# State products of both 64-token chunks of a tile in one PSUM bank, scaled in one operation

### What does this kernel compute?

```python
def step(S, xs):
    q_i, k_i, u_i, w_i, gc_i, qk_i = xs
    v_new = u_i - w_i @ S
    o = (q_i * jnp.exp(gc_i)[..., None]) @ S + qk_i @ v_new
    g_last = gc_i[..., -1:]
    S = S * jnp.exp(g_last)[..., None] + jnp.einsum('bhck,bhcv->bhkv', k_i * jnp.exp(g_last - gc_i)[..., None], v_new)
    return S, o
```

### What was edited?

The O step stands once in a tile, in the slot of the old O1. It takes one bank. For each chunk (`part`), four matmuls with 64 columns of q (the tokens of the chunk) as weights multiply the state that this chunk starts from (Sbf[part]) and write rows 0 to 63 or 64 to 127 of the bank. DVE scales all 128 rows in one operation, with one wait on PE. Nothing stands in the slot of the old O0. The list of steps is 27 long in a period, so the banks of all later steps shift, and the room of the half-slot of the old O0 goes from 4 to 5 in the deal of the attention pieces.

```diff
--- before.py
+++ after.py
@@ -899,10 +899,10 @@
     SCHED, NTILES = nsa_schedule()
     HEAD_STEPS = [["D"], [], ["K"], [], ["KQ"], [], ["XT"], [], ["X0", "Y0"], [], ["X1", "Y1", "M0"]]
     BACK_STEPS = [[], ["X2", "Y2", "M1"], [], ["X3", "Y3", "M2"], [], ["X4", "M3"], [], ["M4", "T"], [], ["W"], []]
-    SCAN_STEPS = [["V0"], ["O0"], ["D0"], [], ["V1"], ["O1"], ["D1"], ["OQ"], [], [], []]
+    SCAN_STEPS = [["V0"], [], ["D0"], [], ["V1"], ["O"], ["D1"], ["OQ"], [], [], []]
     NPERIOD = NT + 2
     REC_READ = {"D": (r_act, "abs"), "K": (r_dve, "Xi"), "KQ": (r_dve, "qkT"), "T": (r_dve, "kdd"), "XT": (r_dve, "Mi"), "W": (r_act, "wTn"),
-                "V0": (r_act, "vnew0"), "V1": (r_act, "vnew1"), "O0": (r_dve, "osb0"), "O1": (r_dve, "osb1"), "D0": (r_dve, "S0"),
+                "V0": (r_act, "vnew0"), "V1": (r_act, "vnew1"), "O": (r_dve, "osb"), "D0": (r_dve, "S0"),
                 "D1": (r_dve, "S1"), "OQ": (r_dve, "ofin"), "OT": (r_dve, "mix")}
     for l in range(5):
         REC_READ[f"X{l}"] = (r_act, f"X{l}")
@@ -1382,10 +1382,13 @@
                 m_ = mm(e, ps[b][:, h4(h)], wTn[:, h, :], Sbf[jc][:, h, :], False, True)
             m_.then_inc(*r_pe.up((f"V{jc}", s, i)))
             yield
-            b = rec_take(e, s, f"O{jc}", i)
-            for h in range(4):
-                m_ = mm(e, ps[b][:, h4(h)], gq[:, h, tsl], Sbf[jc][:, h, :], True, True)
-            m_.then_inc(*r_pe.up((f"O{jc}", s, i)))
+            if jc:
+                b = rec_take(e, s, "O", i)
+                for part in range(2):
+                    half = slice(part * 64, (part + 1) * 64)
+                    for h in range(4):
+                        m_ = mm(e, ps[b][half, h4(h)], gq[:, h, i * 128 + part * 64:i * 128 + part * 64 + 64], Sbf[part][:, h, :], True, True)
+                m_.then_inc(*r_pe.up(("O", s, i)))
             yield
             b = rec_take(e, s, f"D{jc}", i)
             r_act.wait_ge(e, (f"vnew{jc}", s, i))
@@ -1427,13 +1430,12 @@
             stt(e, zT[:, :, tsl], t4v(psb[rec_bank("OT", i)]), gng[:, 0:1], zT[:, :, tsl], ALU.mult, ALU.mult).then_inc(*r_dve.up(("mix", s, i)))
 
         for jc in range(2):
-            rows = slice(jc * 64, (jc + 1) * 64)
-            yield
-            r_pe.wait_ge(e, (f"O{jc}", s, i))
-            if i:
-                r_dve.wait_ge(e, ("ofin", s, i - 1))
-            tt(e, osb[rows, :, :], ps[rec_bank(f"O{jc}", i)][rows, :].rearrange("p (a b) -> p a b", a=4),
-               of_tile(eg_all, i)[rows, :].unsqueeze(2).to_broadcast([64, 4, 128]), ALU.mult).then_inc(*r_dve.up((f"osb{jc}", s, i)))
+            yield
+            if jc:
+                r_pe.wait_ge(e, ("O", s, i))
+                if i:
+                    r_dve.wait_ge(e, ("ofin", s, i - 1))
+                tt(e, osb[:], v4(rec_bank("O", i)), b4(of_tile(eg_all, i)), ALU.mult).then_inc(*r_dve.up(("osb", s, i)))
             yield
             r_pe.wait_ge(e, (f"D{jc}", s, i))
             r_pool.wait_ge(e, (f"Stmp{jc}", s, i))
@@ -1444,7 +1446,7 @@
                     mix(i - 1)
                 yield
         r_pe.wait_ge(e, ("OQ", s, i))
-        r_dve.wait_ge(e, ("osb1", s, i))
+        r_dve.wait_ge(e, ("osb", s, i))
         if i:
             r_pool.wait_ge(e, ("onb", s, i - 1))
         tt(e, ofin[:], v4(rec_bank("OQ", i)), osb[:], ALU.add).then_inc(*r_dve.up(("ofin", s, i)))
```

### Where does the old version spend its time?

One profiled execution on the slowest core, in us unless ns is written; L12 is line 12 of the kernel. 1 busy time (PEld: TensorE's weight loads), 2 busy tenths in 40 slices (PEclk: granted clock), 3 DMA queues, 4 the chain that ended last, 5 costly groups with the idle time before them and its releaser, 6 DMA issues.

```text
span 2676.4 us, 53127 instructions; the slowest of 8 cores (2658.3 to 2676.4 us)
## 1 busy us (share of the span) xinstructions
PE 2279.4 (85%) x17716; PEld 1295.3 (48%) x17716; DVE 1427.0 (53%) x2761; ACT 1315.7 (49%) x2751; POOL 673.2 (25%) x943
## 2 busy tenths in 40 slices
PE   3989678787879999999959896777778799999997
PEld 2644356565654444444425443565556544444443
DVE  5758677777656212211267686777676562122122
ACT  3868467777873111211147774677778631112111
POOL 3001135545540120010030111454555402200100
PEclk9989889998999999999979897899989899999999
DMA  7112000000008774352261110000000177734422
GB/s 167 64 17 32 1 6 6 6 6 6 10 6 263 123 116 97 103 79 48 102 163 48 21 29 1 6 6 6 6 6 10 40 256 118 118 87 103 79 55 87
DMA packets 65688, 167.52 MB, mean 63 GB/s; under 512 B 8976, under 2 KB 9104, under 8 KB 64656
## 3 DMA queue, kind: packets, MB, share of 16 engines
q0 software_dynamic: 40176, 77.85, 18.7%
q1 hardware_dynamic: 25248, 86.27, 9.4%
HBM read 208.37 MB, written 33.55 MB: 90 GB/s over the span
## 4 chain that ended last, share of the span: by engine, by line
PE 63%; DVE 15%; issue 9%; ACT 8%; DMA 2%; POOL 2%; DVEq 1%; ACTq 0%; SPq 0%; POOLq 0%
PE ps L400 61%; DVE s_gacc L414 4%; ACT s_PT L403 2%; DMA s_oxt<-x 1%; ACT s_gacc L403 1%; DVE s_sm L406 1%; DVE s_Sst L406 1%; ACT s_gxbuf L403 1%; DVE s_gM L406 1%; DVEq L59 1%; DMA s_gn_xt<-x 1%; DVE s_impsum L406 1%; ACT s_gq L403 1%; DVE s_selb L411 1%; ACT s_gX L403 1%
## 5 line engine op out<-in xcount | busy, mean ns | idle before, releaser
L403 ACT ACTIVATE s_PT<-ps 128x512 bf16<-128x512 f32 (+3 forms) x1152 | 520.7, 507 | 207.0 <-PE ps L400 197.9
L400 PE MATMUL ps<-s_hT,s_fwgu 128*128 128x512 bf16 x2816 | 612.4, 381 | 4.2 <-DVE s_hT L406 4.2
L400 PEld LDWEIGHTS ps<-s_hT,s_fwgu 128*128 128x128 bf16 x2816 | 276.4, 98 | 339.4 <-issue 10.0
L406 DVE TENSOR_TENSOR s_factT<-ps,s_fsgt 128x512 bf16<-128x512 f32 x176 | 121.7, 692 | 486.7 <-PE ps L400 479.3
L400 PE MATMUL ps<-s_QK 96*128 96x512 bf16 (+3 forms) x1088 | 367.7, 349 | 15.3 <-ACT s_PT L403 11.1
L403 ACT ACTIVATE s_fsgt<-ps 128x512 bf16<-128x512 f32 x176 | 105.1, 597 | 485.0 <-PE ps L400 485.0
L400 PE MATMUL ps<-s_Vtok,s_PT 128*128 128x65 bf16 x3296 | 285.7, 198 | 24.4 <-DVE s_onsa L406 18.3
L400 PE MATMUL ps<-s_fwd,s_factT 128*128 128x512 bf16 x1408 | 304.5, 379 | 0.0
L400 PEld LDWEIGHTS ps<-s_Vtok,s_PT 128*128 128x128 bf16 x3296 | 221.0, 101 | 125.4 <-issue 51.6
L414 DVE SCALAR_TENSOR_TENSOR s_gacc<-s_gxbuf,s_convw,s_gacc 128x512 f32<-128x512 f32 x288 | 213.9, 750 | 55.5 <-ACT s_gacc L403 27.8
L400 PE MATMUL ps<-s_hT,s_gwb 128*128 128x512 bf16 x1024 | 238.0, 383 | 6.0 <-DVE s_nbeta L410 6.0
(11 more groups left out here) (219 smaller groups left out, 3667.8 us busy)
## 6 DMA issues: line engine op xcount, KB each, us to landing
s_fwgu<-wg POOLq DMA_DIRECT2D x88, 256.0 KB, 4.1
s_fwgu<-wu POOLq DMA_DIRECT2D x88, 256.0 KB, 5.0
s_gn_xt<-x SPq DMA_DIRECT2D x32, 512.0 KB, 4.4
s_oxt<-x SPq DMA_DIRECT2D x32, 512.0 KB, 8.4
x2s<-s_ox2t SPq DMA_DIRECT2D x32, 512.0 KB, 6.3
s_fx2t<-x2s SPq DMA_DIRECT2D x32, 512.0 KB, 4.0
out<-s_fx3t SPq DMA_DIRECT2D x32, 512.0 KB, 2.9
s_fwd<-wd POOLq DMA_DIRECT2D x44, 256.0 KB, 6.3
```

What stands on the lines that cost most here:

```text
L400: return e.matmul(out, lhsT, rhs, start=start, stop=stop, skip_group_check=skip)
L403: return e.activation(out=out, in_=in_, func=func, **kw)
L406: return e.tensor_tensor(out=out, in0=in0, in1=in1, op=op)
```

### How fast was the old version?

| | us |
|---|---|
| median of 3 runs | 2678.4 (2678.36 to 2774.76) |
| the profiled execution | 2677.95 |
| its span, slowest core (the 8 cores) | 2676.4 (2658.3 to 2676.4) |
| busy of the span: PE, DVE, ACT, POOL | 85%, 53%, 49%, 25% |
| mixer stage, first and second sequence | about 298 to 802, and 1625 to 2130 |

### What was predicted before the run?

The prediction took PE in program order, stalling wherever a bank was not yet read, to bound the stage. Terms -4.5 - 7 + 4 + 0 = -7.5 us took 2677.95 to 2670.5 us, range 2652 to 2686.

### What happened to the run time?

Run time stayed within half a per cent, down by 0.39%.

The changed kernel is faster by 0.4%: the ratio to the kernel before is 0.9961, 95% interval [0.9947, 0.9975], which is 10.4 us of 2679.3 (7 to 14). Its median of 8 runs, 2684.89 us, lies above that of before, 2679.34 us, because four of its runs fell into the chip's slower state, where the cores of one die run at a lower clock; the ratio leaves such runs out on both sides. The profiled execution took 2665.95 us, 12.0 less than the one of before.

The account below looks back on a forecast made before the run.

Parts of the forecast that it names:

- The scaling: DVE scales O once instead of twice per tile; a fifth of 22 us reaches the end: -4.5 us.
- The stall: PE's 13.9 us wait at the first O step goes, K inherits about 3; two thirds of 10.9 kept: -7 us.
- The switch of the array: 64-column O matmuls on PE cost 0.1 us in and 0.1 out, 32 visits: +4 us.
- The rival that built on slow 64-column matmuls: Slot 5's eight O matmuls, spaced above about 0.13 us, make the kernel slower, 2681 to 2710 us; chance 0.14.
- The sentence on a full drain: If PE's array drained fully at each switch, the term would be 10.6 us and the forecast 3 us later.
- The deal: Attention pieces dealt anew as slot 1's second half gets room 5, not 4: 0, bounds 11 us either way.
- the forecast case: Whole kernel 3 to 20 us faster, 2658 to 2675 us; chance 0.54.
- The absorbed case: O0's stall moves whole to K, M2 or D1, DVE's freed time goes idle: 2675 to 2681 us; chance 0.22.
- the signs to look for: DVE 11 us less busy a stage, eight O matmuls within 0.5 us, stages 3 to 4 us shorter each.

Follow-up runs that it names:

- e5: Kernel before with only the first O step moved to slot 5, two banks and old deal kept: ratio 0.9979, stages 1004.2 us.
- e9: e5 with one bank for both O products, 128-column matmuls, two scalings, old deal: ratio 0.9964, stages 998.8 us.
- e4: Changed kernel with the attention pieces dealt as in the kernel before: ratio 0.9941 to the kernel before, stages 993.0 us.
- e1: Control, the changed kernel itself timed again: ratio 0.9963 to the kernel before, stages 998.4 us.
- e2: Changed kernel with the single 128-row scaling put back into two of 64 rows: ratio 0.9980 to the kernel before, stages 1003.6 us.
- e3: Changed kernel with the eight O matmuls 128 columns wide again, in the same bank: ratio 0.9956 to the kernel before, stages 998.4 us.
- e10: Kernel before with only the attention deal of the changed kernel: ratio 1.0023, stages 1016.5 us.
- e8: e4 with step M1 moved from slot 1 to slot 2: ratio 0.9956 to the kernel before, stages 992.0 us.
- e7: e4 with the eight O matmuls issued in turn to the two column halves: ratio 0.9947 to the kernel before, stages 992.3 us.

### Why the prediction came out as it did

The path from the kernel before to the changed one, one step at a time, by ratios and (in brackets) by the stages:

| step | pair | us | forecast |
|---|---|---|---|
| first O step to slot 5 | before, e5 | -5.6 (-4.6) | |
| one bank for both | e5, e9 | -4.0 (-5.5) | |
| both: the stall at the first O step | before, e9 | -9.6 (-10.0) | -7 |
| one scaling, 64-column matmuls | e9, e4 | -6.2 (-5.8) | -4.5 + 4 |
| new deal of the pieces | e4, e1 | +5.9 (+5.5) | 0 |
| sum | before, e1 | -9.9 (-10.4) | -7.5 |

By the ratios alone the single bank (e5, e9) and the scaling with the narrow matmuls (e9, e4) are not clear of zero, as each is uncertain by about 8 us; that they are there rests on the stages and the rows.

*The scaling: right in its size.* -4.5 was forecast, and e2 gives 4.6 (5.1). The measure behind it, the share of s_gM's busy time that lies on the chain, came out near; Sst's share would have given 9.6 us, twice as much. One kind of operation doesn't show that the measure holds for others.

*The stall: right in its mechanism, too small in its size.* The wait vanished as worked out and K inherited 1.8 us (3 us forecast). 9.6 us (10.0 by the stages) reached the end, where I kept two thirds of 10.9. A part of the gap may be the 0.16 us that each stall costs beyond its idle time, which I left out: at 690 us M1's matmuls start 1.44 us ahead of O0's, 1.22 us more than the 0.22 us of an unbroken four, and the row counts 1.06. The prediction missed that the single bank has a part in it, which it never named: e5 shows that with two banks in slot 5 the same wait comes back at O1.

*The switch of the array: wrong in its sum.* The 0.2 us a visit was read rightly from the 64-row matmuls. The failed sentence is "Their number is unchanged ... at 0.055 us each": 64-column matmuls follow at half that, which returns the 0.2 us. The term was +4 and is about 0 (e3: 1.9 us by the ratios, 0.0 by the stages). The rival that built on slow 64-column matmuls asked for a spacing above 0.13 us; it is 0.03. The sentence on a full drain mixes two sizes: its 10.6 us are PE time, of which 61% is 6.5 us, 2.5 us more than the term.

*The deal: the term put at nothing, wrong.* I took 0 with bounds of 11 us and wrote that nothing in the trace gives the sign. It is +6 in both kernels (e4, e10). Some 3.5 us of it can be seen at M1, which waits for V0's reader: the rows had that wait as the second largest of PE's, and the new deal has 20 pieces between V0 and M1 where the old one has 24. That this wait is the cause of the whole loss is not shown; the waits of the X and Y steps grow as well, by 2.5 us each from e4 to the changed kernel.

So the total lies inside the forecast case in part by luck: two errors, 4 us of switch too much and 3 us of stall too little, make up the third, 6 us of deal left out. The absorbed case was the nearest rival; e8 shows that it is real for another step, where the pieces moved ahead had to wait for ACT themselves.

Of the signs to look for, the eight O matmuls came within 0.5 us (0.36 to the next row), with 0.1 us more ahead of them and behind. Two sizes were off: a stage is about 5.5 us shorter and not 3 to 4, and DVE is 9 us less busy a stage and not 11.

### What carries over to other kernels?

In a program order written by hand, an edit has three effects to be costed apart: what the operation costs, which buffer partner each later step gets, and how a formula that deals filler work around the steps reacts to the changed count. Here the last was worth as much as the operation saved (6 us against 5), and holding the deal fixed (one line, e4) made the same change 6 us better. Before merging two steps, look at the wait ahead of the one that moves. Here it was fully gained only when the new place also had a bank partner that had been read by then (e9) and not when the partner was a step just handed to ACT (e5).

### What did the runs show of the hardware that I had not expected?

Matmuls of 128 rows by 64 columns, streaming 128 columns each, ran at 0.028 us apiece on average (seven steps in 0.205 us) where 128-column ones take 0.056 us (e3). That holds with the halves in turn (e7) and with four on one half ahead of four on the other, though there too the starts come in pairs 0.013 us apart; why matmuls of the same half should pair, these runs don't show. Their weight loads are no shorter for being narrower:

```profile
L400 PEld LDWEIGHTS ps<-s_gSbf,s_gq 128*64 128x64 bf16 x256 | 8.8, 112 | 2.7 <-issue 0.8
```

112 ns each, where the loads of the same tiles with 128 columns take 98 ns in the kernel before and 100 ns in e3. Into and out of such a group costs 0.1 us each (e3 against the changed kernel: starts 0.15 against 0.06 us behind the row ahead, and the next row 0.10 us later behind the last start), as for the 64-row group.
